# Tile 0's layers four picks sooner under tile 1's rows, and the turns of probabilities four picks behind their softmax

**Trace summary.** How to read it: one execution, slowest core, us unless ns; L and a number is a source line. 1 busy time by engine, 2 the same in 40 slices (tenths; PEclk the granted TensorE clock), 3 DMA queues, 4 the chain that set the end, 5 groups by cost and what they waited for, 6 DMA issues and landing times.

```text
span 1801.3 us, 15512 instructions
## 1 busy us (share of the span) xinstructions
PE 1610.5 (89%) x5460; PEld 752.1 (42%) x5460; DVE 749.1 (42%) x1800; ACT 501.3 (28%) x1279; POOL 282.1 (16%) x268
## 2 busy tenths in 40 slices
PE   5998998498569998699899997899999999989998
PEld 3444455165125453243433333344344444455443
DVE  3653146865595556664543445442302100131101
ACT  3311223332232323424344133434411210122210
POOL 1000001323332333322112212222000000000000
PEclk9998999799789999899999998999999999999999
DMA  9545237999999999999999999999977577755774
GB/s 355 212 149 187 112 157 290 406 382 416 421 403 353 399 421 422 421 414 421 390 422 421 420 421 421 392 397 421 376 280 272 229 286 279 302 218 187 275 287 184
DMA packets 94956, 595.21 MB, mean 330 GB/s; under 512 B 7024, under 2 KB 7024, under 8 KB 28192
## 3 DMA queue, kind: packets, MB, share of 16 engines
q1 hardware_dynamic: 56576, 319.28, 45.6%
q0 software_dynamic: 37584, 270.75, 36.7%
q10 hardware_dynamic: 720, 4.19, 0.6%
HBM read 593.15 MB, written 1.05 MB: 330 GB/s over the span
## 4 chain that ended last, share of the span: by engine, by line
PE 76%; DMA 12%; DVE 6%; ACT 2%; issue 2%; SPq 1%; POOL 1%; DVEq 0%; ACTq 0%; POOLq 0%
PE bank L965 35%; PE bank L1128 9%; DMA arena<-in_peer_rows,pidx 8%; PE bank L1043 8%; PE bank L675 7%; PE bank L937 3%; PE bank L928 3%; PE bank L752 2%; PE bank L972 2%; DMA ring<-in_weights 2%; DVE arena L2057 1%; DMA ring<-in_w_mod 1%; PE bank L729 1%; PE bank L1025 1%; SPq L587 1%
## 5 line engine op out<-in xcount | busy, mean ns | idle before, releaser
L1595 POOL DMA_INDIRECT arena<-in_peer_rows,pidx x256 | 277.2, 1083 | 973.4 <-PE bank L1128 653.1
L2057 DVE SCALAR_TENSOR_TENSOR arena<-arena,ring 128x1024 f32<-128x1024 f32 x256 | 306.0, 1222 | 154.2 <-DMA arena<-in_peer_rows,pidx 153.3
L1128 PE MATMUL bank<-arena,keep 128*32 128x512 f32 x1024 | 268.9, 670 | 92.5 <-ACT keep L1553 92.4
L965 PE MATMUL bank<-ring,arena 128*128 128x512 f32 x736 | 319.4, 593 | 2.5 <-issue 2.5
L965 PE MATMUL bank<-ring,hT_all 128*128 128x512 f32 x544 | 241.0, 599 | 4.1 <-issue 4.1
L965 PEld LDWEIGHTS bank<-ring,arena 128*128 128x128 f32 x736 | 138.4, 190 | 171.0 <-issue 170.9
L1128 PEld LDWEIGHTS bank<-arena,keep 128*32 128x32 f32 x1024 | 51.7, 117 | 257.5 <-issue 130.9
L965 PEld LDWEIGHTS bank<-ring,hT_all 128*128 128x128 f32 x544 | 101.9, 191 | 136.4 <-issue 136.4
L1540 ACT ACTIVATE pf<-pf 128x2 f32<-128x2 f32 x128 | 25.9, 203 | 378.8 <-DVE arena L2057 378.6
L2166 DVE TENSOR_TENSOR x_all<-x_all,bank 128x512 f32<-128x512 f32 x40 | 27.5, 688 | 217.4 <-PE bank L1043 121.3
L675 PE MATMUL bank<-ring,hT_all 128*128 128x512 f32 x192 | 87.6, 614 | 3.0 <-DVE hT_all L1672 3.0
(11 more groups left out here) (365 smaller groups left out, 1565.1 us busy)
## 6 DMA issues: line engine op xcount, KB each, us to landing
ring<-in_weights SPq DMA_DIRECT2D x126, 2048.0 KB
ring<-in_w_mod SPq DMA_DIRECT2D x12, 2048.0 KB
ring<-in_w_in SPq DMA_DIRECT2D x6, 2048.0 KB
ring<-in_weights SPq DMA_DIRECT2D x8, 1024.0 KB
arena<-in_peer_rows,pidx POOLq DMA_INDIRECT x256
ring<-in_weights SPq DMA_DIRECT2D x8, 512.0 KB
mem_all<-in_b_mod POOLq DMA_DIRECT2D x3, 512.0 KB, 9.7
hT_all<-in_xT ACTq DMA_DIRECT2D x1, 1024.0 KB, 7.8
```

The source lines that it names most:

```text
L965: m = mm(b[:, :], src[:, k], slot8[w][:, k], start=(k == 0), stop=(k == KC - 1))
L1128: m = mm(acc[b][r:r + 32, :], diag[n % 8], vslot[n % SLOTS][:, b * 512:(b + 1) * 512], start=(n % 128 < 4), stop=(n % 128 >= 124))
L1595: nc.gpsimd.indirect_dma_start(out=row_in[n % SLOTS], out_offset=None, in_=a["peer_rows"], in_offset=bass.IndirectOffsetOnAxis(ap=pidx[:, ...
L2057: stt(uslot[n % SLOTS], uslot[n % SLOTS], 1.0, h2g[n % 4], ALU.mult, ALU.mult, accum_out=pact2[:, 16 * (g % 2) + k:16 * (g % 2) + k + 1]). ...
```

**Starting point.**

- median of 3 runs: 1797.25 us
- profiled execution: 1803.2 us
- its span: 1801.3 us
- TensorE multiplies busy: 1610.5 us (89%)
- VectorE busy: 749.1 us (42%)
- ScalarE busy: 501.3 us (28%)
- bytes read from HBM: 593.15 MB, 330 GB/s over the span
- mean granted clock of TensorE: 0.956

**Reference program.**

```python
def first_block(...):
    ...
    x = x + mod[:, 2] * (jnp.concatenate([ret_lat, diff_lat], axis=-1) @ w_out[layer])
    h2 = modulate(x, norm2_g[layer], mod[:, 3], mod[:, 4])
    x = x + mod[:, 5] * peer_ffn(h2, ...)      # per token 8 heads x 16 rows of expert_u and expert_v
    ...

def mem_cross_attention(h, mem_n, w_q, w_kv, w_o):
    ...
    s = jnp.einsum("bshd,bmhd->bhsm", q, k).astype(jnp.float32) * (MEM_HEAD_DIM ** -0.5)
    p = jax.nn.softmax(s, axis=-1).astype(v.dtype)
    o = jnp.einsum("bhsm,bmhd->bshd", p, v).reshape(bsz, seq, D_MODEL)
    return o @ w_o

def second_block(x, mem, ...):
    for l in range(DEPTH_2):                   # 2 layers
        h = rms_norm_2(x, norm_mix[l])
        if l < N_A:
            x = x + short_conv_mixer(h, conv_w_in[l], conv_w[l], conv_w_out[l])
        else:
            x = x + moba_attention(h, ...)     # block attention, softmax over at most 256 keys
        x = x + mem_cross_attention(...)
        x = x + swiglu(rms_norm_2(x, norm_ffn[l]), w_gu[l], w_down[l])
        ...
    return rms_norm_2(x, norm_final)
```

**Modification.** Tile 0's layers begin at pick 132 in place of 136. The lag of three steps, `pturn0 0`, `bpturn 0` and `pturn1 0` (TensorE's transposes of the probabilities of both memory attentions and of the block attention), is 4 picks in place of 2. VectorE adds tile 0's experts to the residual four picks sooner, since the layers begin from it. The order of the steps and of the weights stays, and so does all that stands behind the last pick.

```diff
@@ memory_steps(l)
     return [(f"turn mem{l}", 2, 2), (f"root mem{l}", 0, 0), (f"q{l} 0", 7, 2), (f"q{l} 1", 7, 0), (f"qturn{l} 0", 2, 2), (f"scores{l} 0", 4, 2),
-            (f"probs{l} 0", 0, 2), (f"pturn{l} 0", 2, 2), (f"values{l} 0", 4, 2), (f"mo{l} 0", 7, 2), (f"mo{l} 1", 7, 0)]
+            (f"probs{l} 0", 0, 2), (f"pturn{l} 0", 2, 4), (f"values{l} 0", 4, 2), (f"mo{l} 0", 7, 2), (f"mo{l} 1", 7, 0)]
@@ STEPS
-            ("bv 1", 7, 0), ("kturn 0", 2, 2), ("bqturn 0", 2, 0), ("bscores 0", 2, 2), ("bprobs 0", 0, 2), ("bpturn 0", 2, 2), ("bvalues 0", 3, 2),
+            ("bv 1", 7, 0), ("kturn 0", 2, 2), ("bqturn 0", 2, 0), ("bscores 0", 2, 2), ("bprobs 0", 0, 2), ("bpturn 0", 2, 4), ("bvalues 0", 3, 2),
             ("bo 0", 7, 2), ("bo 1", 7, 0)] + memory_steps(1) + feed_steps(1) + [("final 0", 0, 2)])
-LAYER_FIRST, PICK_US = 136, 5.2
+LAYER_FIRST, PICK_US = 132, 5.2
 UNDER_ROWS, DOWN = [], [f"dn1 {c}" for c in range(6)]
 _at, _load = LAYER_FIRST, float(LAYER_FIRST)
 for _w, _us, _lag in STEPS:
     _at = max(_at + _lag, 2 * int(_load // 2))
     _load = max(_load, _at) + _us / PICK_US
@@ the vector engine's work between dot products
-                    (4, 0): [lambda: memory_scale(1)], (4, 1): [lambda: memory_scale(0)], (8, 1): [lambda: add_experts(0)]}
+                    (4, 0): [lambda: memory_scale(1)], (4, 1): [lambda: memory_scale(0)], (8, 0): [lambda: add_experts(0)]}
```

**Outcome.** Run time stayed within half a per cent, up by 0.26%.

The changed kernel took 1804.99 us (median of 20 runs) against 1800.01 us for the kernel before (20 runs): a ratio of 1.0026, 95% interval 1.0016 to 1.0036, so 4.7 us slower (0.0026 x 1800). The profiled execution of the changed kernel took 1803.23 us, its span 1801.3 us, the same span as in the profiled execution of before.

A forecast was written before the change was run, and what follows sets the result against it. The prediction took the DMA transfers of gathers and weights to bound the lulls, with TensorE's remaining work behind the last. Its terms, 5.0 - 1.8 - 0.4 = plus 2.8 us, gave 1800 us, with a range of 1790 to 1806 us.

The forecast's parts named there:

- The transfers bound the lulls: At the three turns, TensorE's waits of 8.7, 7.1 and 4.9 us on the probabilities are really waits on the gathers.
- the DMA engines as full from 720 us to the third lull: Under tile 1's rows, gathers and weights fill the engines at 417 to 423 GB/s from 720 us until the third lull.
- Ten us ahead, then five, then level: TensorE runs some 10 us ahead through conv, 5 us ahead until the block attention, level behind its turn.
- The strongest way to the other side: Turn waits are softmax latency; the 5 us lead lasts, plus 1.84 us: about 1790 us (faster by over 0.3%: chance 0.20).
- The third lull, plus 5.0 us: The third turn, at 1173 us, needs two gathers more than before, at 2.5 us each: plus 5.0 us.
- less 0.4 us for VectorE: In the last lull only VectorE's own normalising is spared from the wait, some 0.4 us.
- minus 1.84 us behind it: Behind the third turn two picks fewer remain, taking 1.84 us off TensorE's remaining work.
- nothing but the third lull's position costs: TensorE is level behind the second turn, so only terms at and behind the third turn count: plus 2.8 us.
- TensorE is busy without a gap behind the third lull: The end is the time the last lull is over plus TensorE's remaining work, done without a gap.

**Why the prediction was right in the main, and short by 2 us.**

The prediction was plus 2.8 us, 1800 us, range 1790 to 1806. Measured: plus 4.7 us (2.9 to 6.5), 1805 us; measured once more, plus 4.3 us (1.8 to 7.0), which holds the 2.8. The range held with 1 us to spare, and that has luck in it. The forecast time started from 1797.25 us, the median of three runs of the kernel before, and over 20 runs that kernel took 1800.01 us: of the 5.0 us between the forecast time and the measured one, 2.8 us come from the start and 2.2 us from the sum.

The main cause of the loss, as far as the runs show one, is the position of the work: the changed kernel's third turn and last step stand two picks later than before, with two gathers more ahead of them. ("Turn" is TensorE's transpose of the probabilities; the three turns are those of the first memory attention, the block attention and the second memory attention, and at each TensorE has a lull.) A kernel that only begins its layers two picks later, with no turn moved from its softmax, lost 4.1 us (ratio 1.0023); a kernel that begins six picks sooner and puts the first turn 8 picks behind its softmax, so that all behind it stands where it stood, took 1.0003 of before; with 10 in place of 8, two picks later from there on, 1.0018. The traces agree. Counted from the end of the last multiply of the memory values, ahead of all that differs, the values of the third lull start at 477.0 to 480.8 us in all five traces that have the third turn two picks later, and at 471.7 to 476.3 us in the four that have it at the pick of before.

Position is not shown to be the whole cause. With the third turn alone set 4 picks behind its softmax, so that all behind it stands where it does in the changed kernel, only 0.7 us were lost (ratio 1.0004, interval 0.9992 to 1.0017), 3.0 us less than with the later start on the same chip. Averaged over the measurements, the five ratios with the third turn two picks later are at 1.0019 and the three with it at the pick of before at 1.0006, which leaves 2.3 us to the position (estimate). What makes up the rest of the 4.7 us stays open.

**The transfers bound the lulls: held.** The prediction took TensorE's idle time at the turns for a wait on the gathers. VectorE must have a pick's rows before TensorE may go on, and in the third lull the rows come one by one. VectorE's timeline in that lull (dot products of line 2057, one for a gather, the last ones shown before the copy those of picks 229 and 231 before and of 229 to 233 in the changed kernel; the idle time in brackets; line 2178 is the softmax's normalising, line 1634 the copy of the turned probabilities that the values wait for), first the kernel before, then the changed one, from the second trace of each:

```profile
1168.39 1.23 DVE L2057 SCALAR_TENSOR_TENSOR arena<-arena,ring 128x1024 f32<-128x1024 f32 x1 [1.27 <-DMA arena<-in_peer_rows,pidx]
...
1170.57 0.62 DVE L2178 TENSOR_SCALAR s_all<-s_all,small 128x256 f32<-128x256 f32 x2
...
1173.35 1.23 DVE L2057 SCALAR_TENSOR_TENSOR arena<-arena,ring 128x1024 f32<-128x1024 f32 x1 [0.29 <-DMA arena<-in_peer_rows,pidx]
...
1174.50 0.69 DVE L1634 COPY h_all<-bank 128x512 f32<-128x512 f32 x1
```

```profile
1165.86 1.23 DVE L2057 SCALAR_TENSOR_TENSOR arena<-arena,ring 128x1024 f32<-128x1024 f32 x1 [1.26 <-DMA arena<-in_peer_rows,pidx]
...
1170.84 1.23 DVE L2057 SCALAR_TENSOR_TENSOR arena<-arena,ring 128x1024 f32<-128x1024 f32 x1
...
1173.32 1.23 DVE L2057 SCALAR_TENSOR_TENSOR arena<-arena,ring 128x1024 f32<-128x1024 f32 x1 [1.25 <-DMA arena<-in_peer_rows,pidx]
...
1175.81 1.22 DVE L2057 SCALAR_TENSOR_TENSOR arena<-arena,ring 128x1024 f32<-128x1024 f32 x1 [1.25 <-DMA arena<-in_peer_rows,pidx]
...
1176.96 0.69 DVE L1634 COPY h_all<-bank 128x512 f32<-128x512 f32 x1
```

The rows land 2.49 us apart (1173.32 to 1175.81). From the same gather to the copy it is 6.11 us before and 11.10 us in the changed kernel: 4.99 us more, two gathers. The prediction had 5.0. Counted from the same common point as above, the last dot product ahead of the copy starts at 473.1 and 468.3 us in the two traces of before and at 476.8 and 476.5 us in those of the changed kernel, 6.0 us later in the mean; the values follow 3.2 and 3.4 us behind it before, and 1.9 us behind it in both traces of the changed kernel.

The prediction also read the DMA engines as full from 720 us to the third lull. They are full in the lulls, but not all the way between them. Two windows of the kernel before:

```profile
core 0: us, PE busy (x) PEld busy (x) DVE busy (x) ACT busy (x) POOL busy (x), PEclk, DMA share, GB/s
...
880.00:890.00 10.00, 10.00 (x38) 3.90 (x36) 3.58 (x6) 1.07 (x5) 1.26 (x2) 1.00 0.88 322
...
1150.00:1160.00 10.00, 10.00 (x38) 3.89 (x36) 4.94 (x11) 2.40 (x7) 1.24 (x2) 1.00 0.89 315
```

What the windows of 10 us from 700 to 1180 us miss in sum against 421 GB/s comes to 7.1 and 3.7 us of transfer in the two traces of before and to 6.3 and 8.0 us in those of the changed kernel (estimates). The prediction has no term for this. It may be part of what is missing from its sum, but one program's two traces differ by more than the two programs do.

The Trainium skill says in "DMA: Bandwidth & Descriptors", section "Issuing engines are not separate DMA queues", that transfers begun by the scalar, sync or gpsimd engine run on the same 16 DMA engines and interleave. The trace agrees. The DMA queues of the changed kernel from 1157 to 1168 us, while the gather of 10.67 us was in flight (kind: packets, MB, share of the 16 engines; the software queue has the gathers, the hardware one the weights):

```profile
q0 software_dynamic: 424, 3.14, 67.7%
q1 hardware_dynamic: 204, 1.54, 33.4%
```

A third of the engines went to the weights' ring at the head of the lull; from 1168 to 1180 us the gathers had all of them (101.3% in the same view). Before it was the same at the head of that lull (66.7% and 34.2% from 1159 to 1170 us), so the share of the weights is no effect of the change.

**What TensorE felt of it.** TensorE's timeline of the same lull, the kernel before, then the changed one:

```profile
1171.24 1.97 PE L972 MATMUL bank<-keep,s_all 128*128 128x128 f32 x8 [4.34 <-DVE s_all L2178]
1173.14 3.63 PE L1128 MATMUL bank<-arena,keep 128*32 128x512 f32 x8
1176.70 3.90 PE L1025 MATMUL bank<-h_all,mem_all 128*128 128x128 f32 x32
```

```profile
1168.46 3.11 PE L1128 MATMUL bank<-arena,keep 128*32 128x512 f32 x8 [2.84 <-ACT keep L1553]
1171.51 1.53 PE L972 MATMUL bank<-keep,s_all 128*128 128x128 f32 x8
1173.44 1.91 PE L1128 MATMUL bank<-arena,keep 128*32 128x512 f32 x8 [0.40 <-issue]
1177.75 3.81 PE L1025 MATMUL bank<-h_all,mem_all 128*128 128x128 f32 x32 [2.40 <-issue]
```

Before, the turn itself waited for the probabilities, whose normalising (1170.57) VectorE did behind a dot product that had waited for its gather (1168.39); now the picks' multiplies wait, for the same dot products. The turn no longer waits, but the values do: the 2.40 us put down to "issue" ahead of line 1025 end 0.8 us behind the start of VectorE's copy, and that copy stood behind the dot product of the gather of 1175.81. From the gather named above to the values it is 8.3 us before (1168.39 to 1176.70) and 11.9 us now (1165.86 to 1177.75), so TensorE felt 3.6 of the 4.99 us. Before, part of the wait was hidden under a pair of picks' multiplies that took 3.63 us at a lower granted clock.

**Ten us ahead, then five, then level: held.** The conv's first multiply came 10.8 us sooner (means of 50.9 and 40.1 us), the first values 5.3 us sooner (162.9 and 157.7), the block attention's scores 3.7 us sooner, its values at 411.5 against 411.1 us, level. The lead died in the lulls, as forecast. The strongest way to the other side, a lead of 5 us that lasts to the end, is ruled out by these marks and by the ratio.

**The third lull, plus 5.0 us, less 0.4 us for VectorE, and minus 1.84 us behind it: the sum came out in the traces, its parts did not quite.** Values of the third lull: 474.0 us before, 478.6 us changed, plus 4.6 us. End of the rows: 596.5 and 599.0 us, plus 2.5 us, since two picks fewer are left behind the third lull: from the values to the end of the rows it is 122.5 us before and 120.4 us in the changed kernel, 2.1 us less, where the prediction had 1.84. But of the 4.6 us only 3.0 arise in the third lull itself, from its scores to its values (18.1 and 17.7 us before, 21.8 and 19.9 us changed). The other 1.6 us are there when it begins (scores at 456.1 and 457.7 us in the mean), where the prediction had the two kernels level. The 0.4 us that VectorE was to spare can't be seen in traces that differ by up to 4.6 us for one program.

**The step that missed: that nothing but the third lull's position costs.** The sum came to plus 2.8 us, the runs say plus 4.7 (2.9 to 6.5), and the changed kernel with its third lag back at 2, all its work from the block attention's turn on at the picks of before, was still at 1.0013 (0.9997 to 1.0029), 2.3 us. The term given to the two lengthened lulls ahead of the third was zero. In the traces of the three kernels with those two lags at 4, the scores of the third lull start at 457.7 us in the mean; in the three with all lags at 2 up to there and the start of before, 455.9. That is 1.8 us, within the spread of single traces (454.0 to 458.2 for identical programs up to that mark). It can't simply be added to the 2.8 us: in the marks it is already part of the 4.6 us at the values and of the 2.5 us at the end of the rows. So the traces show a loss of about 2.5 us, the runs one of 4.7, and where the difference arises stays open. Against a cost of the lengthened lulls stands the long first lull alone, which cost nothing that could be measured (1.0003, scores of the third lull at 455.3).

**What the prediction did not look at: the other end.** The prediction took as given that TensorE is busy without a gap behind the third lull. That holds for the changed kernel and, but for 0.2 us, for the one before; it does not hold in general. With the start four picks sooner and no lag added, the values of the third lull came 5.0 to 9.6 us sooner, and the kernel was 7.8 us slower (ratio 1.0043): the steps ended seven picks ahead of the last one, and TensorE idled 9.6 us between the last gathers at a low clock. So the longer lags kept the work spread to the last pick, and the sooner start is worse without them (1.0043) than with them (1.0026). The three lags with the start of before weren't tried: the last step would stand at pick 258, behind the last one.

**What to carry to other kernels.**

Where work of one engine is laid between the items of a stream that the DMA engines bound, ask for each lull how many items must have landed by then: moving a step by an item should move the end by that item's transfer time, less the engine time that it takes from behind. For two items that was 5.0 less 2.1 us by the traces here; by the runs it was 4.1 us in one kernel and 0.7 us in another, so such a sum gives the size and not the last microsecond. A lag added to hide a wait hides nothing if the next instruction waits for the same item; here the waits came to 48.0 us before and 48.5 us after. Read in the trace what stands ahead of the releaser on its own engine. And look at both ends of the stream: work that ends ahead of the last item leaves the rest of the stream bare, and at a third of a per cent two single traces can't show the loss, so read the same marks in several.

**What was not expected of the hardware.**

- The same program, up to the same instruction, reached it 699.3 to 706.1 us after the span's start in ten traces, a spread of 6.8 us in a stretch full of gathers. Behind the last row all ten took 499.6 to 502.1 us.
- A lull costs twice: a block of eight of the picks' multiplies took 1.91 us at full granted clock and 3.1 to 3.6 us behind an idle time of 2.8 to 5.8 us, with a granted clock of 0.54 to 0.83 in the windows shown around such lulls, so part of each at the lower of the two levels (1.2 and 2.4 GHz). In the Trainium skill, "TensorE: Matmul & The Clock Gate", section "What's actually happening", the default state of the array is throttled and activity releases it; by that rule a lull is followed by slow multiplies, and the traces agree: 1.00 was granted from 1200 to 1250 us, where TensorE had no gap.
- A gap put down to "issue" need not be one: 2.26 and 2.40 us ahead of the third values were the wait for VectorE's copy.
